# A gated unit's product moved from VectorE to GpSimd, its plus one folded into a bias row

### What is the reference?

```python
def expert_block(args):
    tok, e = args
    hb = x2[tok] @ w_exp_in[e] + b_exp_in[e]
    x_glu, x_lin = hb[:, :D_EXPERT], hb[:, D_EXPERT:]
    x_glu = jnp.minimum(x_glu, SWIGLU_LIMIT)              # 7.0
    x_lin = jnp.clip(x_lin, -SWIGLU_LIMIT, SWIGLU_LIMIT)
    act = x_glu * jax.nn.sigmoid(SWIGLU_ALPHA * x_glu) * (x_lin + 1.0)
    return act @ w_exp_out[e] + b_exp_out[e]
...
# D_MODEL = D_EXPERT = 1024, SEQ = 512, N_EXPERTS = 32, TOP_K = 4, all float32
```

### Which lines change?

VectorE's second clip now runs with limits that are one higher (8 and -6), since the linear half comes out of PSUM with one already added: a fourth bias row, which is 1 for the two banks of the linear half and 0 for the others, joins the bias matmul. It is set once, ahead of the first bias load. The fused (lin + 1) * glu of VectorE is gone. GpSimd makes lin * glu ahead of its product with the sigmoid, with a drain between.

```diff
--- before.py
+++ after.py
@@ -1106,7 +1106,7 @@
 
         slots_picked, sel_ready = sem("slots_picked"), sem("sel_ready")
         slots_ready, gathered = sem("slots_ready"), sem("gathered")
-        bias_in_ready, one_ready = sem("bias_in_ready"), sem("one_ready")
+        bias_in_ready, one_ready, plus_one_set = sem("bias_in_ready"), sem("one_ready"), sem("plus_one_set")
         b_out_in, gateT_ready, gateT_copied = sem("b_out_in"), sem("gateT_ready"), sem("gateT_copied")
         offer_ready, offer_copied, offer_out = sem("offer_ready"), sem("offer_copied"), sem("offer_out")
         hi_done, chunk_used = sem("hi_done"), sem("chunk_used")
@@ -1157,9 +1157,10 @@
                         src = bias_dram[bass.ds(e, 1), n, :, :].rearrange("a m c -> (a m) c")
                         sp.dma_start(bias_in[32 * n:32 * n + 3, :], src).then_inc(bias_in_ready, 16)
 
-                bias(0, 0)
                 for i in range(NT):
                     sp.dma_start(b_out[E * i:E * i + E, :], t["b_exp_out"]).then_inc(b_out_in, 16)
+                sp.wait_ge(plus_one_set, 1)
+                bias(0, 0)
 
                 half = RAW - IN_CHUNKS
                 with sp.Fori(1, E - 1) as i:
@@ -1313,6 +1314,9 @@
                 def swiglu(v):
 
                     pool.wait_ge(lin_ready, v + 1)
+                    held()
+                    pool.tensor_tensor(lin, lin, glu, ALU.mult)
+                    pool.drain()
                     pool.wait_ge(sig_ready, v + 1)
                     held()
                     pool.tensor_tensor(lin, lin, sig[:, :], ALU.mult).then_inc(act_ready, 1)
@@ -1420,12 +1424,8 @@
                         dve.wait_ge(offer_out, 16 * NT)
                     dve.tensor_scalar(glu.rearrange("p (a n) -> p a n", a=2), psum[:, 0:2, :], SW_LIMIT, None,
                                       ALU.min).then_inc(glu_ready, 1)
-                    dve.tensor_scalar(lin.rearrange("p (a n) -> p a n", a=2), psum[:, 2:4, :], SW_LIMIT, -SW_LIMIT,
-                                      ALU.min, ALU.max)
-
-                def swiglu(v):
-                    dve.drain()
-                    dve.scalar_tensor_tensor(lin, lin, 1.0, glu, ALU.add, ALU.mult).then_inc(lin_ready, 1)
+                    dve.tensor_scalar(lin.rearrange("p (a n) -> p a n", a=2), psum[:, 2:4, :], 1.0 + SW_LIMIT,
+                                      1.0 - SW_LIMIT, ALU.min, ALU.max).then_inc(lin_ready, 1)
 
                 def over_list():
 
@@ -1472,6 +1472,8 @@
                     dve.drain()
                     dve.memset(ov_base[:, OVER:OVER + 1], 0.0).then_inc(over_ready, 1)
 
+                dve.memset(bias_in[0:64, :], 0.0)
+                dve.memset(bias_in[64:P, :], 1.0).then_inc(plus_one_set, 1)
                 dve.memset(dst_row[:, :], 0)
                 dve.memset(slot[:, :, :], 0.0)
                 dve.drain()
@@ -1485,7 +1487,6 @@
                         slots(2)
                     if q == IN_CHUNKS:
                         clip(0)
-                        swiglu(0)
                         x_part(1)
                     part(0, q)
                 def step(i, last=False):
@@ -1499,7 +1500,6 @@
                     for c in range(IN_CHUNKS + AHEAD, EXP_CHUNKS + AHEAD):
                         part(i - 1, begins(1) + c)
                         if c == IN_CHUNKS + AHEAD:
-                            swiglu(i)
                             x_part(i + 1)
                     a_part(i)
 
@@ -1521,7 +1521,6 @@
                         for c in range(IN_CHUNKS):
                             part(n, MAIN + c)
                         clip(E + n)
-                        swiglu(E + n)
                         a_part(E + n)
                         for c in range(IN_CHUNKS, EXP_CHUNKS):
                             part(n, MAIN + c)
@@ -1603,7 +1602,7 @@
                     if is_first(v):
                         pe.wait_ge(one_ready, 1)
                     for n in range(4):
-                        r = slice(32 * n, 32 * n + 3)
+                        r = slice(32 * n, 32 * n + 4)
                         last = pe.matmul(psum[:, n, :], one_row[r, :], bias_in[r, :], start=False, stop=True)
                     last.then_inc(hidden_ready, 1)
```

### What does the profiler show before the change?

The page is one execution under the profiler, slowest core; times in us unless marked ns, Lnnn a source line. Parts: engine busy times, 40 slices in busy tenths (PEclk is TensorE's granted clock), DMA queues, the critical chain, the costliest instruction groups (busy, mean ns, idle before and its releaser), DMA issues. The chain is left out here.

```text
span 1543.6 us, 20556 instructions
## 1 busy us (share of the span) xinstructions
PE 1423.2 (92%) x6453; PEld 1111.8 (72%) x6453; DVE 1290.4 (84%) x1105; ACT 974.0 (63%) x709; POOL 619.7 (40%) x359
## 2 busy tenths in 40 slices
PE   5999979909899999999999999999999999999980
PEld 3466548806688888888888888888888888888870
DVE  4433356363999999999999999999999999999994
ACT  2244650123777777777777777777777777777742
POOL 5100214133345544455544555444554445544111
PEclk9999999858899999999999999999999999999995
DMA  7211135436799999999999999999999999999914
GB/s 237 84 58 55 38 119 215 189 138 177 298 340 389 388 384 384 380 391 390 389 391 389 387 390 385 382 381 387 389 391 391 389 388 390 387 385 380 385 44 151
DMA packets 102982, 471.11 MB, mean 305 GB/s; under 512 B 9832, under 2 KB 24426, under 8 KB 70186
## 3 DMA queue, kind: packets, MB, share of 16 engines
q1 hardware_dynamic: 89904, 429.68, 70.4%
q0 software_dynamic: 9936, 36.18, 9.9%
q10 hardware_dynamic: 3114, 4.90, 1.1%
HBM read 444.44 MB, written 26.28 MB: 305 GB/s over the span
## 5 line engine op out<-in xcount | busy, mean ns | idle before, releaser
L1382 DVE TENSOR_TENSOR lo<-raw,hi 128x2048 fp32r<-128x2048 f32 x384 | 904.7, 2406 | 21.6 <-ACT hi L1204 21.5
L1204 ACT ACTIVATE hi<-raw 128x2048 fp32r<-128x2048 f32 x384 | 729.4, 1917 | 216.2 <-PE banks L1579 210.8
L1579 PE MATMUL banks<-hi,x_hi 128*128 128x512 f32 x1024 | 283.4, 399 | 9.3 <-DVE lo L1382 8.1
L1299 POOL TENSOR_SCALAR sel<-cst,rank_e 128x128 bf16<-128x128 f32 x132 | 211.5, 1616 | 184.5 <-issue 184.5
L1579 PE MATMUL banks<-lo,x_hi 128*128 128x512 f32 x1024 | 276.5, 392 | 0.0
L1579 PE MATMUL banks<-hi,x_lo 128*128 128x512 f32 x1024 | 275.3, 391 | 0.0
L1579 PEld LDWEIGHTS banks<-lo,x_hi 128*128 128x128 f32 x1024 | 193.9, 189 | 41.6
L1579 PEld LDWEIGHTS banks<-hi,x_lo 128*128 128x128 f32 x1024 | 193.3, 189 | 41.3
L1579 PEld LDWEIGHTS banks<-hi,x_hi 128*128 128x128 f32 x1024 | 189.2, 190 | 46.2 <-issue 9.0
L1318 POOL TENSOR_TENSOR glu_lin<-glu_lin,ye 128x1024 f32<-128x1024 f32 x32 | 77.0, 2407 | 300.3 <-DVE glu_lin L1428 300.3
L1579 PE MATMUL banks<-hi,a_hi 128*128 128x512 f32 x512 | 161.6, 397 | 4.9 <-DVE a_lo L1413 4.9
(11 more groups left out here) (261 smaller groups left out, 1294.1 us busy)
## 6 DMA issues: line engine op xcount, KB each, us to landing
raw<-in_w_exp_in SPq DMA_DIRECT2D x256, 1024.0 KB, 9.9
raw<-in_w_exp_out SPq DMA_DIRECT2D x128, 1024.0 KB, 10.3
raw<-in_w_in SPq DMA_DIRECT2D x9, 1024.0 KB, 8.1
raw<-in_w_out SPq DMA_DIRECT2D x4, 1024.0 KB, 5.1
x<-in_x SPq DMA_DIRECT2D x4, 512.0 KB, 6.4
h_dram<-x SPq DMA_DIRECT2D x4, 512.0 KB, 2.6
bias_in<-bias_dram SPq DMA_DIRECT2D x128, 3.0 KB
s<-acc_dram SPq DMA_DIRECT2D x4, 512.0 KB, 5.4
```

The costliest lines, as they stand in the source:

```text
L1204: act.activation(hi[:, c0 % PARTS, :], raw[:, c0 % RAW, :], ACT.Copy).then_inc(hi_done, 1)
L1299: pool.tensor_scalar(sel[:, i, :], cst[:, C_IOTA:C_IOTA + SLOTS], rank_e[:, i:i + 1], None, ALU.is_equal)
L1382: dve.tensor_tensor(lo[:, c0 % PARTS, :], raw[:, c0 % RAW, :], hi[:, c0 % PARTS, :].bitcast(F32), ALU.subtract).then_inc(lo_done, 1)
L1579: last = pe.matmul(psum[:, bank + n, :], s[:, k, :], w[:, at:at + 512], start=(first and m == 0 and new), stop=(closes and m == steps - 1 ...
```

### What were the times without the change?

| | |
|---|---|
| median of three runs | 1540.63 us (1537.31 to 1541.31) |
| profiled execution, and its span | 1545.58 us, 1543.6 us |
| mean granted clock of TensorE | 0.958 |
| busy: TensorE, VectorE, ScalarE, GpSimd | 92%, 84%, 63%, 40% |
| `lo` subtractions on VectorE | 384, 904.7 us |
| GpSimd's product in the gated unit (L1318) | 32, 77.0 us |
| one step: bias matmuls (L1607) at 911.91 and at 947.10 | 35.19 us |

### What was expected?

The prediction took TensorE's products to bound the 35.19 us step, with collisions of VectorE and GpSimd in SBUF adding 1.5 us in each of 31 steps, 46 us. It forecast 1587 us, 80% range 1545 to 1610.

### Faster or slower?

Slower: a run takes 2.3% more time than it did.

The changed kernel takes 1575.12 us (median of 6 runs, 1570.74 to 1576.31), against 1539.56 us for the kernel before in the same comparison: ratio 1.0227, 95% interval 1.0211 to 1.0242, slower by 35.6 us. The forecast was 1587 us in 1545 to 1610.

What follows compares the result with a forecast made beforehand.

Steps and rivals of the forecast that it cites:

- TensorE sets the step, so a lighter VectorE gains almost nothing: Expert loop: TensorE's products alone need the 35.19 us step, so taking work from VectorE alone can give almost nothing.
- The start times alone look free: GpSimd's pair could begin about 916.7 and end near 921.6; the transposes need the activation at about 924.
- Products in SBUF exclude each other; work from PSUM doesn't take part: A `lo` subtraction beside GpSimd's product took 3.72 us, not 2.28, losing 1.44; `x_lo`, reading PSUM, lost nothing.
- Either VectorE waits for both products, or GpSimd waits behind subtractions: After the clip: VectorE stalls up to 4.4 us, about 1.8 us a step, or the activation comes about 1.6 us late.
- 1.5 us a step: The loss taken for each of 31 steps of the expert loop, 46 us in all.
- No slack for the first weight chunk either: First weight chunk finished just as TensorE came to it (924.75), so there is no slack to hide VectorE's stalls.
- The bias rows cost nothing: The four-row bias product and the later first bias load were claimed to cost nothing.

### Why was the prediction right, and where it was not?

The main cause: VectorE's `lo` subtractions, with both operands in SBUF, and GpSimd's products lock each other out to the end of an instruction. A GpSimd product that took 2.41 us takes 4.29 and 4.15 us in the changed kernel, the activation is ready 8.9 us after the clips, and TensorE, which had no idle time before, waits for it in each of 31 steps, 29.4 us in all. Before, the activation was ready at 922.60, 1.5 us ahead of its transposes at 924.08. The step goes from 35.19 to 36.29 us; 31 x 1.10 = 34.1 of the 35.6 us. That it is the exclusion and not the amount of work was shown by taking one operand of one subtraction per step from PSUM: the same number of products and 2.34 us of VectorE for that subtraction gave 2.41 us for each product and 1536.25 us for the kernel (ratio 0.9986, 0.997 to 1.0002).

- **TensorE sets the step, so a lighter VectorE gains almost nothing.** Right. With the product left out of both engines VectorE's busy time fell from 198 to 191 us in 200, TensorE stayed at 200.00, and the kernel took 1536.26 us against 1539.49 (ratio 0.9983, 0.9967 to 0.9998).
- **The start times alone look free.** Right as a warning: the start times gave 5.1 us from the end of the clips to the end of both products. With one operand of the subtraction beside the first product taken from PSUM it was 5.2 us, and there was no loss. A sum of durations from the old timeline would have forecast no change.
- **Products in SBUF exclude each other; work from PSUM doesn't take part.** Right. It was read from one number of the kernel before, a subtraction of 3.72 us among those of 2.28, next to 1.57 us of overlap. In the changed kernel each collision shows it in both directions. The Trainium skill, SBUF — State Buffer, section "Who interferes with whom", says that a VectorE instruction with two SBUF inputs contends with a GpSimd instruction that reads SBUF. Its section "SBUF: two separate sides" says that whichever of the two starts first holds the ports for its whole length, while the other fully blocks. The trace agrees, with 2.27 us for the subtraction that was first and 4.29 us for the product begun 0.26 us behind it.
- **Either VectorE waits for both products, or GpSimd waits behind subtractions.** The prediction took either 4.4 us of stalls on VectorE and about 1.8 us a step, or a late activation from GpSimd. This "either, or" failed: both happen, in turn. Each engine has its next instruction waiting when the other ends, so the pair of products ends at the clips' end plus a subtraction, a product, a subtraction and a product. VectorE stalls for 1.1 and 2.2 us in one step, 3.3 us in place of 1.4, and GpSimd for 1.9 and 1.7 us.
- **1.5 us a step.** The mechanism was right, the size was not: 1.10 us. The sum put the ready activation at 925.6 in the old timeline, 13.7 us after the start of the bias matmul (911.91). It came 13.1 us after it (938.83 against 925.72). Half of the difference is the chain behind the clips, 8.9 us in place of 9.1: a product that has waited ends 2.24 to 2.28 us after the subtraction and not 2.41. The other half is that the clips themselves came 0.3 us sooner behind the bias matmul (1.90 us, 927.62, in place of 2.21 us, 914.12 in the row below). The estimate took their place from the old timeline, where VectorE was full, as if it could not move. In the changed kernel VectorE waits for ScalarE 38 times and not 12, which fits with its having caught up while TensorE waited; this was not tried by itself. The 0.14 us from the ready activation to the transposes, which the sum left out, goes the other way. The forecast of 46 us was 10 us too much.

```profile
914.12 1.21 DVE L1421 TENSOR_SCALAR glu_lin<-banks 128x1024 f32<-128x1024 f32 x1
```

- **No slack for the first weight chunk either.** This step failed. In the kernel before, the chunk's low half ended at 924.75 and its products began at 924.89, but the fused product that left VectorE's queue brought this subtraction forward: it begins 3.3 us after the clips in place of 4.6. In the changed kernel the low half ends at 936.59 and the products begin at 939.79. VectorE's stalls do cost time once the activation doesn't, by the second chunk: with the wait for the activation removed and all stalls kept, the kernel took 1551.81 us, 12.3 us over the kernel before, and TensorE began the second chunk 0.15 us after its low half was done. That is 0.40 us a step and not 1.8. The two losses don't add: the 0.40 us lies inside the 1.10 us of the longer chain.
- **The bias rows cost nothing.** Right: with the fold kept and the product back on VectorE the kernel took 1538.53 us (ratio 0.9993, 0.9977 to 1.001).

### What carries over to other kernels?

Before work goes from VectorE to GpSimd, look at what VectorE runs beside it: a two-operand SBUF instruction there turns a 2.4 us product into one of over 4 us, and here it showed as a longer duration of both, not as a wait of either. The old trace tells it in advance by the maximum of a group's durations against its median. Then ask who reads the result and how much time it has: one lengthened product fitted into this kernel's slack and two did not. A busy engine that doesn't set the step was not worth relieving here: 7 us less of VectorE's time in 200 gave 0.2%.

### What did the runs show of the hardware that was not expected?

In the changed kernel's pair of products the two engines alternate: subtraction, product, subtraction, product, subtraction. The instruction that waits is drawn as busy from its issue. All eight pairs between 800 and 1100 us have the same lengths, 4284 to 4299 ns and 4149 to 4158 ns.

GpSimd's small compares (`sel`, 128x128) are held up too: in the kernel before they last from 598 to 3327 ns, with a median of 1494, for one and the same shape.

```profile
L1299 POOL TENSOR_SCALAR sel<-cst,rank_e x36: 598/1494/3327, 797.6 to 1085.5; 128x128 bf16<-128x128 f32 x36
```

Their trace also shows that alternation is no rule:

```profile
936.81 2.28 DVE L1382 TENSOR_TENSOR lo<-raw,hi 128x2048 fp32r<-128x2048 f32 x1
938.67 3.02 POOL L1299 TENSOR_SCALAR sel<-cst,rank_e 128x128 bf16<-128x128 f32 x1 [6.15 <-issue]
939.01 2.28 DVE L1382 TENSOR_TENSOR lo<-raw,hi 128x2048 fp32r<-128x2048 f32 x1
...
944.03 0.61 POOL L1299 TENSOR_SCALAR sel<-cst,rank_e 128x128 bf16<-128x128 f32 x1
```

The compare that began at 938.67, 0.42 us before a subtraction ended, let the next subtraction pass as well, which took its usual 2.28 us, and ended 0.40 us after that one. The compare at 944.03, between two subtractions, took 0.61 us. GpSimd's second product in the changed kernel began 1.91 us before the subtraction beside it ended, and came next. Whether it is this lead that decides who comes next was not tried, nor were the compares by themselves.
